# Third mixer of a three-layer block: attention steps of four head groups placed at other weight pieces

### Which function is being tuned?

```python
def dilated_attention(q, k, v, positions, g_q, g_k):
    q = partial_rope(rms_norm_2(q, g_q), positions).astype(jnp.float32) * (ATTN_HEAD_DIM ** -0.5)
    k = partial_rope(rms_norm_2(k, g_k), positions).astype(jnp.float32)
    v = v.astype(jnp.float32)
    outs, lses = [], []
    for window, dilation in DILATED_PATTERNS:      # ((128, 1), (512, 4), (2048, 16))
        o, l = dilated_window_branch(q, k, v, window, dilation)
        outs.append(o)
        lses.append(l)
    wts = jax.nn.softmax(jnp.stack(lses, axis=0), axis=0)
    return jnp.einsum('gbsh,gbshd->bshd', wts, jnp.stack(outs, axis=0))

def second_block(...):
    h = rms_norm_2(x, g_mix[i])
    q, k, v, z, xbc, dt_raw = jnp.split(h @ w_in[i], splits, axis=-1)
    ...
    attn = dilated_attention(q.reshape(shp), k.reshape(shp), v.reshape(shp), positions, g_q[i], g_k[i])
    attn = rms_norm_2(attn.reshape(bsz, s_len, D_ATTN), g_attn_out[i]).astype(x.dtype)
    ssm = ssd_mixer(z, xbc, dt_raw, ...)
    x = x + jnp.concatenate([attn, ssm], axis=-1) @ w_out[i]
    ...
```

### Which lines change?

On TensorE, ScalarE and VectorE the steps of the four groups are placed at other pieces. Scores of groups 0 and 1 are made after pieces 21 and 23 (20 and 26 before), of 2 and 3 after 29 and 31 (30 and 34 before). Shares are turned after pieces 25, 28, 33 and 36 (25, 29, 33 and 37 before). The key factors move from piece 18 to 19, the rotation of the queries from 19 to 20, the turning of the values from 24 to 26. The waits of TensorE are moved to match: the odd group's scores wait for the maxima of the group ahead, and the turned values for the copied shares of group 0.

```diff
--- before.py
+++ after.py
@@ -855,8 +855,7 @@
                 spread_halves(nrm, 4, 8)
 
             def values_transposed():
-                pe.wait_ge(qk_roped, B0 + 2)
-                pe.wait_ge(negmax_ready, B0 + 1)
+                pe.wait_ge(probsT_copied, B0 + 1)
                 pe.wait_ge(acc_free, 4 + W_IN2 + XBC2)
                 for kb in range(TB):
                     for c in range(8):
@@ -871,7 +870,9 @@
                 for i in reversed(range(4)):
                     h = 4 * n + i
                     half = slice(64 * (h % 2), 64 * (h % 2) + 64)
-                    if i == 0 and n:
+                    if n % 2:
+                        pe.wait_ge(negmax_ready, B0 + n)
+                    elif i == 0 and n:
                         pe.wait_ge(heads_copied, B0 + n)
                     for b in range(TB):
                         last = mm(ps[:, 4 + i, b * T:(b + 1) * T], proj[half, Q2 + h // 2, b * P:(b + 1) * P],
@@ -880,6 +881,7 @@
 
             def heads2(n):
                 pe.wait_ge(probsT_copied, B0 + n + 1)
+                pe.wait_ge(vt_copied, LAYERS + 1)
                 for i in range(4):
                     h = 4 * n + i
                     o = ps[64 * (i % 2):64 * (i % 2) + 64, 4, i // 2 * T:(i // 2 + 1) * T]
@@ -889,9 +891,9 @@
                 last.then_inc(heads_ready, 1)
 
             def probs_transposed2(n):
-                pe.wait_ge(negmax_ready, B0 + n + 1)
-                if n == 0:
-                    pe.wait_ge(vt_copied, LAYERS + 1)
+                pe.wait_ge(negmax_ready, B0 + 2 * (n // 2) + 2)
+                if n % 2:
+                    pe.wait_ge(heads_copied, B0 + n)
                 probs_T(B0 + n, 4, s_ha[:, (n + 1) % 2])
 
             def group_products():
@@ -951,32 +953,34 @@
                     query_key_sums2()
                 elif m == 17:
                     rotated2(0, K2)
-                elif m == 18:
+                elif m == 19:
                     key_factors()
-                elif m == 19:
+                elif m == 20:
                     rotated2(1, Q2)
-                elif m == 20:
+                elif m == 21:
                     head_scores2(0)
-                elif m == 24:
-                    values_transposed()
+                elif m == 23:
+                    head_scores2(1)
                 elif m == 25:
                     probs_transposed2(0)
                 elif m == 26:
+                    values_transposed()
+                elif m == 27:
                     heads2(0)
-                    head_scores2(1)
+                elif m == 28:
+                    probs_transposed2(1)
                 elif m == 29:
-                    probs_transposed2(1)
-                elif m == 30:
                     heads2(1)
                     head_scores2(2)
+                elif m == 31:
+                    head_scores2(3)
                 elif m == 33:
                     probs_transposed2(2)
                 elif m == 34:
                     heads2(2)
-                    head_scores2(3)
+                elif m == 36:
+                    probs_transposed2(3)
                 elif m == 37:
-                    probs_transposed2(3)
-                elif m == 38:
                     heads2(3)
                 elif m == 39:
                     token_sums(7, SU0 + 3)
@@ -1468,21 +1472,20 @@
                     sines()
                 elif m == 16:
                     query_key_squares2()
-                elif m == 21:
+                elif m == 22:
                     exps2(0)
-                elif m == 22:
+                elif m == 23:
                     scaled2(0)
+                elif m == 24:
+                    exps2(1)
                 elif m == 25:
+                    scaled2(1)
                     probs2(0)
-                elif m == 26:
+                elif m == 27:
                     heads2(0)
-                elif m == 27:
-                    exps2(1)
                 elif m == 28:
-                    scaled2(1)
+                    probs2(1)
                 elif m == 29:
-                    probs2(1)
-                elif m == 30:
                     heads2(1)
                 elif m == 31:
                     exps2(2)
@@ -1490,15 +1493,14 @@
                     scaled2(2)
                 elif m == 33:
                     probs2(2)
+                    exps2(3)
                 elif m == 34:
                     heads2(2)
                 elif m == 35:
-                    exps2(3)
+                    scaled2(3)
                 elif m == 36:
-                    scaled2(3)
+                    probs2(3)
                 elif m == 37:
-                    probs2(3)
-                elif m == 38:
                     heads2(3)
                 elif m == 39:
                     attention_hi2(range(4))
@@ -2160,27 +2162,26 @@
                     query_key_factors()
                 elif m == 17:
                     roped(K2, 8, cs2[:, 1], sq_k2[:], 4, B0 + 1)
-                elif m == 18:
+                elif m == 19:
                     keys_scaled()
-                elif m == 19:
+                elif m == 20:
                     roped(Q2, 8, cs2[:, 1], sq_q2[:], 4, B0 + 2)
-                elif m == 20:
+                elif m == 21:
                     maxima2(0)
-                elif m == 21:
+                elif m == 22:
                     probs2(0)
+                elif m == 23:
+                    maxima2(1)
                 elif m == 24:
+                    probs2(1)
+                elif m == 26:
                     values_copied()
-                elif m == 26:
-                    maxima2(1)
-                elif m == 27:
-                    probs2(1)
-                elif m == 30:
+                elif m == 29:
                     maxima2(2)
                 elif m == 31:
                     probs2(2)
-                elif m == 34:
                     maxima2(3)
-                elif m == 35:
+                elif m == 33:
                     probs2(3)
                 elif m == 39:
                     attention_lo2(range(4))
```

### Where does the old version spend its time?

How to read it: one execution, slowest core, us unless ns; L and a number is a source line. 1 busy time by engine, 2 the same in 40 slices (tenths; PEclk the granted TensorE clock), 3 DMA queues, 4 the chain that set the end, 5 groups by cost and what they waited for, 6 DMA issues and landing times.

```text
span 3389.2 us, 44160 instructions
## 1 busy us (share of the span) xinstructions
PE 3354.1 (99%) x17976; PEld 2887.2 (85%) x17976; DVE 2047.5 (60%) x1889; ACT 1618.1 (48%) x1632; POOL 128.7 (4%) x89
## 2 busy tenths in 40 slices
PE   7999999999999999999999999999999999999999
PEld 7998888888888998888888888989989888888887
DVE  5765565556556656656655656567777555555555
ACT  4554544444445464544444445336644544444443
POOL 2120000000000010000000000010020000000000
PEclk9999999999999999999999999999999999999999
DMA  6435555555554435555555554533354455555554
GB/s 244 144 137 182 184 193 186 186 186 189 193 188 177 149 122 188 181 192 189 188 186 186 186 191 158 187 125 137 136 193 157 159 189 186 188 192 189 186 192 167
DMA packets 85990, 600.52 MB, mean 177 GB/s; under 512 B 9392, under 2 KB 11488, under 8 KB 14192
## 3 DMA queue, kind: packets, MB, share of 16 engines
q1 hardware_dynamic: 84128, 591.43, 48.4%
q0 software_dynamic: 1744, 7.34, 0.6%
HBM read 596.64 MB, written 2.10 MB: 177 GB/s over the span
## 4 chain that ended last, share of the span: by engine, by line
PE 95%; DVE 2%; ACT 1%; DMA 1%; POOL 0%; issue 0%; SPq 0%; POOLq 0%; DVEq 0%
PE ps L499 24%; PE ps L501 24%; PE ps L500 24%; PE ps L467 6%; PE ps L468 6%; PE ps L469 6%; PE ps L508 2%; DVE w_lo L1657 1%; DMA w_raw<-in_weights 1%; PE ps L591 0%; PE ps L580 0%; PE ps L662 0%; POOL square_sums L385 0%; ACT scores_h L1157 0%; PE ps L550 0%; DVE scores_h L1749 0%
## 5 line engine op out<-in xcount | busy, mean ns | idle before, releaser
L1136 ACT ACTIVATE w_hi<-w_raw 128x2048 fp32r<-128x2048 f32 x558 | 1067.0, 1914 | 1145.0 <-DMA w_raw<-in_weights 1144.9
L1657 DVE TENSOR_TENSOR w_lo<-w_raw,w_hi 128x2048 fp32r<-128x2048 f32 x558 | 1281.1, 2300 | 497.2 <-ACT w_hi L1136 496.3
L499 PE MATMUL ps<-w_hi,actb_hi 128*128 128x512 f32 x1920 | 749.4, 390 | 0.0
L501 PE MATMUL ps<-w_lo,actb_hi 128*128 128x512 f32 x1920 | 747.1, 389 | 0.0
L500 PE MATMUL ps<-w_hi,actb_lo 128*128 128x512 f32 x1920 | 747.1, 389 | 0.0
L467 PE MATMUL ps<-act_hi,w_hi 128*128 128x256 f32 x1728 | 502.9, 291 | 14.2 <-DVE act_lo L1674 9.1
L468 PE MATMUL ps<-act_lo,w_hi 128*128 128x256 f32 x1728 | 492.5, 285 | 0.0
L469 PE MATMUL ps<-act_hi,w_lo 128*128 128x256 f32 x1728 | 492.3, 285 | 0.0
L499 PE MATMUL ps<-w_hi,h_hi 128*128 128x512 f32 x1216 | 476.4, 392 | 0.0
L501 PE MATMUL ps<-w_lo,h_hi 128*128 128x512 f32 x1216 | 473.4, 389 | 0.0
L500 PE MATMUL ps<-w_hi,h_lo 128*128 128x512 f32 x1216 | 473.3, 389 | 0.0
(11 more groups left out here) (327 smaller groups left out, 2730.2 us busy)
## 6 DMA issues: line engine op xcount, KB each, us to landing
w_raw<-in_weights SPq DMA_DIRECT2D x558, 1024.0 KB, 4.8
w_raw<-in_weights SPq DMA_DIRECT2D x4, 512.0 KB, 8.2
x_features<-in_xT SPq DMA_DIRECT2D x4, 512.0 KB, 8.5
x_stream<-in_x POOLq DMA_DIRECT2D x1, 2048.0 KB, 11.0
mem_sb<-in_mem POOLq DMA_DIRECT2D x4, 512.0 KB, 4.8
out_x<-x_stream SPq DMA_DIRECT2D x4, 512.0 KB, 2.8
w_s_sb<-in_w_s POOLq DMA_DIRECT2D x2, 512.0 KB, 7.6
consts_sb<-in_consts POOLq DMA_DIRECT2D x1, 686.5 KB, 8.5
```

The lines of the kernel that those rows point to most:

```text
L499: mm(o, a_hi, hi, start=first and c == 0, stop=False)
L501: end = mm(o, a_hi, lo, start=False, stop=last and c == 3)
L1136: A(w_hi[:, s], w_raw[:, s], ACT.Identity).then_inc(hi_done, 1)
L1657: tt(w_lo[:, s], w_raw[:, s], hi_of(w_hi[:, s]), ALU.subtract).then_inc(w_ready, 1)
```

### What were the times without the change?

| | |
|---|---|
| time, median of 3 runs | 3391.1 us |
| profiled execution, its own time / span | 3391.03 / 3389.2 us |
| PE busy | 3354.1 us (99%) |
| DVE busy | 2047.5 us (60%) |
| ACT busy | 1618.1 us (48%) |
| POOL busy | 128.7 us (4%) |
| HBM traffic | 177 GB/s over the span |

### Faster or slower?

New time over old: 0.9977, so close to no change.

The kernel after takes 3383.9 us (median of 16 runs, 3382.26 to 3385.24) against 3391.84 us of the kernel before (16 runs): ratio 0.9977, 95% interval 0.997 to 0.9983. That is 7.9 us, or 0.23%, less. The predicted time was 3385.0 us in a range of 3382.5 to 3387.5.

What follows compares the result with a forecast made beforehand. TensorE was taken to bound the whole kernel (PE busy 99%). Gains of 3.7 us at the transposes and 2.4 us at the key factors made 6.1 us: 3391.1 - 6.1 = 3385.0 us, range 3382.5 to 3387.5.

Steps and rivals of the forecast that it cites:

- the wait at the key factors: TensorE's wait for the rotated keys before spreading the key factors would vanish, gaining 2.4 us by its weight-load gap.
- The waits of the transposes: TensorE's three waits at transposes of shares for groups 1 to 3 would vanish, gaining 3.7 us by weight loads.
- what the prediction let cancel: On TensorE, two more interruptions of pieces and two fewer places where scores directly follow head outputs were taken to cancel.
- The slack: Between scaling and transposes, two pieces or more would lie, so slack would grow by about one piece, 5.76 us.
- 1.6 us had been estimated: Thin slack of about 1.6 us for shares of group 3 behind their scaling; if opened, perhaps 1 us lost.
- about 1 us had been estimated: Thin slack of about 1 us for group 0's head outputs behind the copied values; if opened, perhaps 1 us lost.
- Within 0.2%: Whole kernel's time changing by no more than 0.2%, chance 0.59; the likeliest time was 0.18% less.
- faster by over 0.2%: Whole kernel's time falling by more than 0.2%, chance 0.37.
- The way to slower that was named: Bunched ScalarE delivers rounded weights late; TensorE waits some 3 us at three places, giving about 3394 us; slower, chance 0.04.

### Why was the prediction right in time and short in one term?

**Main cause.** TensorE sets the time here (99% busy). The change takes away its four waits in the attention of the third mixer, 2.3 us at the key factors and 3.2 us at three transposes, and the half clock that followed the first of them. By the traces the stretch concerned falls by 8.85 us, from 186.67 to 177.82 us. With the later key factors alone the stretch was 5.47 us shorter (the kernel 3387.35 against 3392.01 us), with the regrouped heads alone 3.36 us (3388.76 us). The kernel takes 3383.9 us against 3391.84 us, 7.9 us less; 6.1 us had been forecast, and 3383.9 us lies inside the forecast range of 3382.5 to 3387.5 us. That the forecast time is only 1.1 us off is in part luck: it started from a median of 3 runs that is 0.7 us below the later one of 16. The interval of the gain, 5.8 to 10.2 us, takes in 6.1 us as well; that a term was short is read from the traces.

**The term that was mis-sized: the wait at the key factors.** The prediction put it at its weight-load gap, 2.4 us, and took that figure for the whole loss. In the profiled executions it was 5.5 us. Behind the idle gap of 2.3 us the granted clock fell to 0.50 for nearly 7 us; the key factors took 5.03 us instead of 3.60, and the next piece 2248.28 - 2240.73 = 7.55 us instead of 2249.28 - 2243.43 = 5.85, together 3.1 us. When the same gap was filled with 20 matmuls that nothing reads, the clock stayed at 1.00 there and the stretch was 3.07 us shorter, with the key factors as late as before (its median of 3389.82 us is 2.2 us less than 3392.01 us, and the interval takes in no change). Over all executions a mean clock of 0.995 came up in 20 of 38 of the two kernels with the idle gap and in none of 38 of the three without it; whether each of the former had the fall is not shown. The prediction could have seen the fall: the granted clock of the kernel before over 2235 to 2260 us was 0.86, in a profile whose page has a 9 for the clock in every slice.

The Trainium skill's page "TensorE: Matmul & The Clock Gate", section "Part 1: The HAM clock gate (the 'warmup' mystery)", names two states of the array's clock, 1.2 GHz when idle and 2.4 GHz when busy, and says that it is set by how busy the engine has been. The trace agrees on the levels: 0.50 and 1.00, with values between only in stretches that hold a switch. It also shows 0.50 where TensorE was never idle, over 2214 to 2216 us of the kernel before, behind 32 matmuls with 2 columns each. The Trainium skill's opening page, "Trainium Kernel Development and Optimization", section "Performance Expectations", calls matmul busy time a bad measure of how near a kernel is to its roofline, because matmuls are pipelined. The trace agrees that it misleads, by way of the clock: between 2240 and 2242 us PE is busy 2.00 of 2.00 us at half clock.

**The waits of the transposes.** The step that they vanish (3.7 us by the weight loads) came out: none is left, and the regrouped heads alone brought 3.36 us. The 0.3 us between the two is all that is left for what the prediction let cancel, the two more interruptions of the pieces against the two fewer places where scores follow head outputs. These waits, 0.4 and twice 1.4 us long, lowered no clock: it was 1.00 from 2290 to 2384 us of the kernel before, where all three lie.

**The slack was forecast too large.** The reason given for their vanishing, that with two pieces or more between scaling and transposes the slack grows by about one piece, 5.76 us, failed for groups 2 and 3. By the diff only group 1 gets more pieces there (scaling after piece 25, transposes after 28); in groups 2 and 3 one piece lies between them as before (32 and 33, 35 and 36), and the extra piece lies between scores and exponentials (in group 3 another between exponentials and scaling). In the kernel after, ScalarE's timeline has the scaling of these groups (L1172), and ahead of it a convolution step (start us, length us, idle before):

```profile
2331.78 0.42 ACT L1441 ACTIVATE arena<-conv_tmp 128x256 f32<-128x256 f32 x1 [6.91 <-DVE conv_tmp L2090]
...
2341.99 3.29 ACT L1172 ACTIVATE scores_h<-scores_h,softmax_small 128x256 f32<-128x256 f32 x8
...
2363.03 3.30 ACT L1172 ACTIVATE scores_h<-scores_h,softmax_small 128x256 f32<-128x256 f32 x8
```

VectorE's timeline of the same kernel has the copy of the values (L2076) and the maxima of group 2:

```profile
2297.68 2.28 DVE L2076 COPY vt<-ps 128x2048 f32<-128x2048 f32 x1
...
2322.05 3.22 DVE L1751 SCALAR_TENSOR_TENSOR scores_h<-ps,query_factors,consts_sb 128x256 f32<-128x256 f32 x8
...
2327.62 0.17 DVE L1759 TENSOR_SCALAR softmax_small<-softmax_small 128x8 f32<-128x8 f32 x1
```

TensorE's timeline of the same kernel has the work that uses them, the heads of group 0 (L889) and the transposes of groups 2 and 3 (L591):

```profile
2301.03 2.00 PE L889 MATMUL ps<-pt,vt 128*64 128x256 f32 x16
...
2345.70 1.91 PE L591 MATMUL ps<-consts_sb,scores_h 128*128 128x128 f32 x16
...
2366.82 1.91 PE L591 MATMUL ps<-consts_sb,scores_h 128*128 128x128 f32 x16
```

Group 2's scaling ends at 2341.99 + 3.29 = 2345.28 us, 0.4 us ahead of its transposes, which had waited 1.4 us before: the slack grew by some 1.8 us. Group 3's ends at 2366.33 us, 0.5 us ahead (1.6 us had been estimated). The values are copied by 2299.96 us, 1.1 us ahead of the heads (about 1 us had been estimated). The maxima of group 2 were done at 2327.79 us, but in ScalarE's program a convolution step stood ahead of the exponentials. That step was held until 2331.78 us, 4.0 us later, by VectorE, which had been at the maxima and then made a weight remainder and its own part of the convolution: most of the extra piece was used up there. So no wait opened, but by half a microsecond, and that is luck rather than the slack that was forecast.

**The forecast chances.** "Within 0.2%" was held likeliest (0.59) and "faster by over 0.2%" second (0.37). The ratio of 0.9977 falls on the faster side; its interval, 0.997 to 0.9983, reaches over that bound. By the traces the 3.1 us of clock make the difference. The way to slower that was named, rounded weights coming late, did not show: TensorE's weight loads waited for no rounded weight and 0.2 us for a remainder in the whole stretch, as before.

### What carries over to other kernels?

Where TensorE bounds, price a gap by two things: its length, and what the granted clock does in the stretch behind it, read in stretches of a few microseconds; here a gap of 2.3 us cost 5.5 us. Busy shares hide the second part. Look at more than one execution before the second part is counted on, as a gap of 2.4 us elsewhere in the same kernels had half clock behind it in three traces of five. When work is moved to gain slack, count the pieces between the two steps in the code itself, and look at what stands ahead of the delivering step in its engine's program: here a step that waited for a third engine ate 4.0 us of the slack.

### What did the runs show that was not expected?

A single idle gap of 2.3 us in a kernel that is 99% busy was followed by nearly 7 us of half clock, worth 3.1 us, in the trace of the kernel before and again when only the regrouping of the heads was kept; gaps of up to 1.4 us, three in the same stretch, were followed by none. Twenty useless matmuls in the gap made the stretch 3.07 us shorter. Yet a gap alone does not settle it: further on, at about 2640 to 2648 us, the same idle 2.37 us amid the same work was followed by some 3.4 us at 0.50 in three traces and by 1.00 in two, and at about 2214 us all five traces fall to 0.50 with no gap at all.
